# Order of the first value weights and of the last head pair in a stick-breaking attention layer

## The diff under test

- Loads: the weights of the first value group are issued after x tile 7, ahead of the core's own x rows (`x tile KT`) and of the first q and gate weights. Before, own rows, q and gate, values was the order.
- Weights are loaded and split in units of 1024 columns (512 KB), two each for q and gate and for values, with a semaphore of their own. VectorE makes all the `_lo` parts of them. Before, GpSimd made the heads of the first q and gate and value weights, and VectorE the tails.
- First steps: three value tiles run before the first `qg` step, and the later steps of pair 0 shift behind further value tiles.
- End: q, gate and K of the last pair run ahead of value tiles 4 to 7 of the last group, and its scores run between these. `out` starts after them, in the order 0 to 7. Three of the split output weights have other places.
- The reads of transposed weights and of the values' banks are steps of their own (`turn_read`, `o_read`); before, they came with `turn_w` and `values`.
- 36 warm-up matmuls in place of 16.

The diff, cut to its core:

```diff
--- before.py
+++ after.py
@@ -48,8 +48,7 @@
 W_SIZE = W_COLS[V_].stop
-HEADS = (slice(0, DM), slice(W_COLS[K_].start, W_COLS[K_].stop - 3 * P), slice(W_COLS[V_].start, W_COLS[V_].start + DM))
-TAILS = tuple(slice(head.stop, whole.stop) for head, whole in zip(HEADS, W_COLS))
+UNITS = tuple(tuple(slice(a, a + DM) for a in range(whole.start, whole.stop, DM)) for whole in W_COLS)
 PIECE_STARTS = (0, 2, 4)
@@ -69,12 +68,12 @@
 YB = PROJ
 X_BUFS = 4
-WARM_UP = 16
+WARM_UP = 36
 CHUNKS = 3
 V_READS = KT // 2
-OUT_ORDER = (0, 1, 3, 4, 5, 6, 2, 7)
+OUT_ORDER = tuple(range(PAIRS))
 STORES = (slice(0, HALF), slice(HALF, 3 * DM // 4), slice(3 * DM // 4, DM))
...
 def schedule():
-    steps = [("first", 0, 0), ("k_read", 0, 0), ("k_read", 0, 1), ("split_w", 2, K_), ("qg", 0, 0), ("qg", 0, 1),
-             ("v", 0, 0), ("turn_qg", 0, 0), ("split_w", 1, QG_), ("v", 0, 1), ("v_read", 0, 0), ("z", 0, 0),
-             ("z", 0, 1), ("v", 0, 2), ("z", 0, 2), ("k_read", 1, 0), ("k_read", 1, 1), ("v", 0, 3), ("v_read", 0, 1),
-             ("qg", 1, 0), ("qg", 1, 1), ("split_w", 2, QG_), ("v", 0, 4), ("turn_qg", 1, 0), ("v", 0, 5),
-             ("v_read", 0, 2), ("turn_w", 0, 0), ("v", 0, 6), ("turn_w", 0, 1), ("turn_w", 0, 2), ("v", 0, 7),
-             ("v_read", 0, 3), ("split_w", 1, V_)]
...
+    steps = [("first", 0, 0), ("k_read", 0, 0), ("k_read", 0, 1), ("own", 0, 0), ("split_w", 0, (QG_, 0)),
+             ("split_w", 0, (QG_, 1)), ("split_w", 2, (K_, 0)), ("v", 0, 0), ("v", 0, 1), ("v_read", 0, 0),
+             ("v", 0, 2), ("qg", 0, 0), ("qg", 0, 1), ("v", 0, 3), ("turn_qg", 0, 0), ("v_read", 0, 1),
+             ("split_w", 1, (QG_, 0)), ("split_w", 1, (QG_, 1)), ("v", 0, 4), ("z", 0, 0), ("z", 0, 1), ("v", 0, 5),
+             ("v_read", 0, 2), ("z", 0, 2), ("k_read", 1, 0), ("k_read", 1, 1), ("qg", 1, 0), ("qg", 1, 1),
+             ("split_w", 2, (QG_, 0)), ("split_w", 2, (QG_, 1)), ("v", 0, 6), ("turn_qg", 1, 0), ("turn_w", 0, 0),
+             ("turn_read", 0, 0), ("v", 0, 7), ("v_read", 0, 3), ("turn_w", 0, 1), ("turn_read", 0, 1),
+             ("turn_w", 0, 2), ("turn_read", 0, 2), ("split_w", 1, (V_, 0)), ("split_w", 1, (V_, 1))]
...
-    p = PAIRS - 1
-    steps += [("out", 0, 0), ("out", 1, 0), ("z", p, 0), ("z", p, 1), ("out", 0, 1), ("out", 1, 1), ("z", p, 2),
-              ("split_wo", 2, 0), ("out", 3, 0), ("out", 3, 1), ("out", 4, 0), ("turn_w", p, 0), ("split_wo", 7, 0),
-              ("out", 4, 1), ("turn_w", p, 1), ("residual", 0, 0), ("turn_w", p, 2), ("out", 5, 0), ("values", p, 0),
-              ("values", p, 1), ("gate", p, 0), ("out", 5, 1), ("out", 6, 0), ("out", 2, 0), ("out", 6, 1),
-              ("out", 7, 0), ("out", 2, 1), ("out", 7, 1)]
...
+    p, o, g = PAIRS - 1, PAIRS - 2, GROUPS - 1
+    steps += [("qg", p, 0), ("qg", p, 1), ("split_wo", 0, 0), ("split_wo", 1, 0), ("k", p, (0, 0)), ("turn_w", o, 0),
+              ("turn_read", o, 0), ("turn_qg", p, 0), ("k", p, (0, 1)), ("k_read", p, 0), ("turn_w", o, 1),
+              ("turn_read", o, 1), ("turn_w", o, 2), ("turn_read", o, 2), ("k", p, (1, 0)), ("split_wo", 3, 0),
+              ("k", p, (1, 1)), ("k_read", p, 1), ("split_wo", 4, 0), ("v", g, 4), ("z", p, 0), ("v", g, 5),
+              ("v_read", g, 2), ("z", p, 1), ("z", p, 2), ("split_wo", 2, 0), ("v", g, 6), ("split_wo", 5, 0),
+              ("turn_w", p, 0), ("v", g, 7), ("v_read", g, 3), ("turn_w", p, 1), ("split_wo", 6, 0), ("out", 0, 0),
+              ("out", 1, 0), ("values", o, 0), ("values", o, 1), ("turn_read", p, 0), ("turn_read", p, 1),
+              ("o_read", o, 0), ("o_read", o, 1), ("gate", o, 0), ("split_wo", 7, 0), ("out", 0, 1), ("out", 1, 1),
+              ("out", 2, 0), ("out", 2, 1), ("turn_w", p, 2), ("turn_read", p, 2), ("out", 3, 0), ("out", 3, 1),
+              *values(p), ("gate", p, 0), ("out", 4, 0), ("out", 4, 1), ("residual", 0, 0), ("out", 5, 0),
+              ("out", 5, 1), ("out", 6, 0), ("out", 7, 0), ("out", 6, 1), ("out", 7, 1)]
     return steps
...
-            elif n == 0:
-                engine.wait_ge(head_split[part], 1)
-                engine.wait_ge(tail_split[part], 1)
             else:
-                engine.wait_ge(w_split[part], n - GROUP + 1 if part == K_ else n)
+                engine.wait_ge(w_split[part], n - GROUP + 1 if part == K_ else len(UNITS[part]) * n + u + 1)
         def wo_parts(e):
...
                 before = GROUP - 1 if part == K_ and n == GROUP else n - 1
-                if before >= 0:
-
-                    wait_split(sp, part, before)
                 source = (w_qg, w_k, w_v)[part]
-                sp.dma_start(w_raw[:, W_COLS[part]], source[n]).then_inc(w_loaded[part], 16)
+                for u, cols in enumerate(UNITS[part]):
+                    if before >= 0:
+
+                        wait_split(sp, part, before, u)
+                    sp.dma_start(w_raw[:, cols], source[n, :, u * DM:(u + 1) * DM]).then_inc(w_loaded[part][u], 16)
...
                 sp.dma_start(x_raw[:, 0, cols], xT[0, :, cols]).then_inc(x0_loaded[h], 16)
             load_piece(1, 0)
-            for n in range(1, KT + 1):
+            for n in range(1, KT):
                 load_x(n)
                 if n in PIECE_AFTER:
                     for p in range(GROUP):
                         load_piece(p, PIECE_AFTER[n])
+            load_w(0, V_)
+            load_x(KT)
             load_w(0, QG_)
-            load_w(0, V_)
             sp.dma_start(ident[:, :], identity).then_inc(consts_loaded, 16)
...
@@ -407,8 +414,11 @@
             def keys(p, h, piece):
                 if piece == 0:
-                    wait_split(pe, K_, p)
-                    if p % GROUP or p == GROUP:
+                    wait_split(pe, K_, p, 0)
+                    if p == PAIRS - 1:
+
+                        pe.wait_ge(v_split, V_READS * (GROUPS - 1) + h + 1)
+                    elif p % GROUP or p == GROUP:
                         pe.wait_ge(v_split, V_READS * ((p - 1) // GROUP) + 2 + h + 1)
                     else:
...
@@ -420,17 +430,20 @@
             def project_v(g, kt):
-                if kt == 0:
-
-                    wait_split(pe, V_, g)
                 if kt in (0, 2):
                     pe.wait_ge(k_split, k_parts(GROUP * g, kt // 2))
                 elif kt in (4, 6):
                     pe.wait_ge(v_split, V_READS * g + kt // 2 - 1)
+                    if g == GROUPS - 1:
+
+                        pe.wait_ge(k_split, k_parts(PAIRS - 1, kt // 2 - 2))
                 at = kt % 2 * V_COLS
                 for k in range(KT):
+                    if kt == 0 and k % (KT // 2) == 0:
+
+                        wait_split(pe, V_, g, k // (KT // 2))
                     start = W_COLS[V_].start + k * V_COLS
                     for product in range(3):
                         x = (x_hi, x_hi, x_lo)[product][:, k, kt * P:(kt + 1) * P]
@@ -443,7 +456,6 @@
             def project_qg(p, piece):
                 if piece == 0:
-                    wait_split(pe, QG_, p)
                     if p == 0:
                         pe.wait_ge(x_lo_done, KT + 2)
...
-                    pe.wait_ge(k_split, k_parts(PAIRS - 1, h))
+                    pe.wait_ge(v_split, V_READS * GROUPS - 1 + h)
                 pe.wait_ge(gated_split, e + 1)
...
-                act.wait_ge(w_loaded[part], 16 * (n + 1 - (GROUP if part == K_ else 0)))
+            def w_high(n, part, u):
+
+                act.wait_ge(w_loaded[part][u], 16 * (n + 1 - (GROUP if part == K_ else 0)))
                 if part == QG_ and n:
                     act.wait_ge(qg_done, n)
                 elif part == K_:
                     act.wait_ge(k_done, 2 * (n if n > GROUP else 1))
                 elif part == V_ and n:
                     act.wait_ge(v_done, V_READS * n)
-                copy(w_hi[:, W_COLS[part]], w_raw[:, W_COLS[part]]).then_inc(w_hi_done[part], 1)
+                copy(w_hi[:, UNITS[part][u]], w_raw[:, UNITS[part][u]]).then_inc(w_hi_done[part], 1)
             def k_high(p, h):
...
-                elif e in (3, 4):
+                elif e == 7:
                     act.wait_ge(v_done, V_READS * GROUPS)
                 else:
+                    act.wait_ge(v_done, V_READS * (GROUPS - 1) + 2)
                     act.wait_ge(k_done, 2 * PAIRS - (0 if e == 2 else 1))
                 copy(wo_parts(e)[0], halves(wo_raw(e))).then_inc(wo_hi_done, 1)
...
             piece_high(1, 0)
-            for n in range(1, KT + 1):
+            for n in range(1, KT):
                 x_high(n)
                 if n in PIECE_AFTER:
                     for p in range(GROUP):
                         piece_high(p, PIECE_AFTER[n])
-            w_high(0, QG_)
-            w_high(0, V_)
+            for u in range(2):
+                w_high(0, V_, u)
             for step, p, i in STEPS:
                 if step == "split_w":
-                    w_high(p, i)
+                    w_high(p, *i)
+                elif step == "own":
+                    x_high(KT)
```

(111 more changed lines are left out.)

## What the kernel has to compute

```python
def stick_breaking_attention(q, k, v):          # for each block of queries
    z = einsum('bhqd,bhkd->bhqk', qb, kb) * scale
    past = arange(q1)[None, :] < arange(q0, q1)[:, None]
    log_1mb = where(past, log_sigmoid(-z), 0.0)
    rev_cs = cumsum(log_1mb, reverse=True)
    w = where(past, exp(log_sigmoid(z) + rev_cs - log_1mb), 0.0)
    out = einsum('bhqk,bhkd->bhqd', w, vb)

def hybrid_layer(x, w_in, w_out, ln_g, ln_b):
    q, k, v, g = split(einsum('bsd,de->bse', x, w_in), 4)
    o = stick_breaking_attention(heads(q), heads(k), heads(v))
    y = einsum('bse,ed->bsd', o * silu(g), w_out)
    return layer_norm(ALPHA * x + y, ln_g, ln_b)
```

## Where the time went without the edit

| | before |
|---|---|
| time, median of 3 runs | 299.28 us (284.83 to 304.9) |
| time of the profiled execution | 286.66 us |
| its span, slowest core (core 0) | 284.6 us (all cores 278.8 to 284.6) |
| granted TensorE clock, core 0 | 0.971 |
| busy PE / DVE / ACT / POOL | 93% / 59% / 47% / 12% |
| chain that ended last | PE 80%, DMA 9%, DVE 5%, ACT 2%, POOL 1% |
| value tiles (L438) | 768 matmuls, 218.5 us of PE busy time |
| keys (L384) | 336 matmuls, 129.8 us of PE busy time |

### Profiler output for the unedited kernel

One profiled execution on the slowest core, in us unless ns is written; L12 is line 12 of the kernel. 1 busy time (PEld: TensorE's weight loads), 2 busy tenths in 40 slices (PEclk: granted clock), 3 DMA queues, 4 the chain that ended last, 5 costly groups with the idle time before them and its releaser, 6 DMA issues.

```text
span 284.6 us, 4264 instructions; the slowest of 8 cores (278.8 to 284.6 us)
## 1 busy us (share of the span) xinstructions
PE 265.4 (93%) x1708; PEld 241.9 (85%) x1708; DVE 167.9 (59%) x242; ACT 133.6 (47%) x240; POOL 34.8 (12%) x40
## 2 busy tenths in 40 slices
PE   5799579999999999999999999999999999999690
PEld 4688379999888999988889999988889999888480
DVE  0345372985588953541896915353969546456936
ACT  2554545753557604431946315424657164447320
POOL 1440260000030130002001300001005000050000
PEclk9799959999999999999999999999999999999898
DMA  5996962406033200300342202100892003200002
GB/s 95 292 314 215 310 192 104 150 2 223 9 138 130 93 2 0 150 0 0 121 142 109 76 0 97 53 2 0 189 397 81 0 22 127 70 6 1 0 2 74
DMA packets 7219, 28.39 MB, mean 100 GB/s; under 512 B 800, under 2 KB 1696, under 8 KB 5664
## 3 DMA queue, kind: packets, MB, share of 16 engines
q1 hardware_dynamic: 7200, 28.12, 29.8%
HBM read 27.59 MB, written 0.52 MB: 99 GB/s over the span
## 4 chain that ended last, share of the span: by engine, by line
PE 80%; DMA 9%; DVE 5%; ACT 2%; POOL 1%; issue 1%; SPq 0%; DVEq 0%; ACTq 0%
PE ps L438 31%; PE ps L384 23%; PE ps L461 9%; DMA x_raw<-in_xT 6%; PE ps L537 5%; PE ps L498 4%; PE ps L514 4%; DMA w_raw<-in_w_qg 3%; PE ps L552 3%; DVE keep L818 1%; POOL w_lo L949 1%; ACT w_hi L593 1%; PE ps L475 1%; ACT x_hi L593 1%; DVE x_raw L911 1%
## 5 line engine op out<-in xcount | busy, mean ns | idle before, releaser
L438 PE MATMUL ps<-w_hi,x_hi 128*128 128x256 f32 x256 | 73.4, 287 | 0.0
L438 PE MATMUL ps<-w_hi,x_lo 128*128 128x256 f32 x256 | 72.6, 283 | 0.0
L438 PE MATMUL ps<-w_lo,x_hi 128*128 128x256 f32 x256 | 72.5, 283 | 0.0
L438 PEld LDWEIGHTS ps<-w_hi,x_hi 128*128 128x128 f32 x256 | 49.2, 192 | 0.3
L438 PEld LDWEIGHTS ps<-w_lo,x_hi 128*128 128x128 f32 x256 | 49.2, 192 | 0.4
L438 PEld LDWEIGHTS ps<-w_hi,x_lo 128*128 128x128 f32 x256 | 49.1, 192 | 0.0
L384 PE MATMUL ps<-x_hi,w_hi 128*128 128x512 f32 x112 | 43.8, 402 | 3.6 <-ACT x_hi L593 3.6
L384 PE MATMUL ps<-x_hi,w_lo 128*128 128x512 f32 x112 | 43.1, 395 | 0.0
L384 PE MATMUL ps<-x_lo,w_hi 128*128 128x512 f32 x112 | 42.9, 395 | 0.0
L593 ACT ACTIVATE w_hi<-w_raw 128x2048 fp32r<-128x2048 f32 (+3 forms) x26 | 35.9, 1389 | 7.4 <-DMA w_raw<-in_w_k 3.7
L774 DVE TENSOR_TENSOR w_lo<-w_raw,w_hi 128x2048 fp32r<-128x2048 f32 (+1 forms) x16 | 30.4, 1900 | 14.0 <-ACT w_hi L593 14.0
(11 more groups left out here) (98 smaller groups left out, 415.9 us busy)
## 6 DMA issues: line engine op xcount, KB each, us to landing
w_raw<-in_w_qg SPq DMA_DIRECT2D x8, 1024.0 KB, 4.9
w_raw<-in_w_v SPq DMA_DIRECT2D x4, 1024.0 KB, 6.7
w_raw<-in_w_out SPq DMA_DIRECT2D x8, 512.0 KB, 5.2
x_raw<-in_xT SPq DMA_DIRECT2D x7, 512.0 KB, 8.2
w_raw<-in_w_k SPq DMA_DIRECT2D x6, 512.0 KB, 5.5
x_raw<-in_xT SPq DMA_DIRECT2D x2, 256.0 KB, 6.8
x_raw<-in_xT_own SPq DMA_DIRECT2D x1, 512.0 KB, 6.1
x_raw<-in_ln_g SPq DMA_DIRECT2D x1, 512.0 KB, 6.7
```

The source lines that it names most:

```text
L438: mm = nc.tensor.matmul(ps[:, PROJ[kt // 2 % 2], at:at + V_COLS], x, w, start=(k == 0 and product == 0), stop=(k == KT - 1 and product == 2))
```

## Expected

The prediction took TensorE, busy 93% of the span, as the bound, with waits only near both ends. Start 6.5, warm-ups 1 and tail 3.5 sum to 11 us off 286.66: about 275.5 us, range 270 to 286.

## On the chip

The changed kernel takes 282.25 us, median of 4 runs (281.74 to 282.52). The kernel before took 284.83 and 284.73 us in two of its four runs; the other two, 299.28 and 304.9 us, were slow executions and are left out. The forecast was 11 us.

A forecast was written before the change was run, and what follows sets the result against it.

The forecast's parts named there:

- That step: At the start: second value unit split, first keys read, bank free at about 32 us; 6.5 of 7.4 us won.
- the hole: After the first key matmuls: TensorE's 4.8 us weights wait plus 2.6 us at reduced clock, 7.4 us in all.
- the value tiles ahead of q and gate: In the first steps: three value tiles cover the landing of the q and gate weights; no separate size given.
- the term for the warm-ups: Before the first key matmuls: 36 warm-ups keep TensorE busy almost until these; at most 1.3 us, counted as 1.
- the one for the tail: At the end: last pair's scores before the last value tiles hide its scans; 3.5 of about 4.1 us won.
- the clock of 0.84: In the tail: TensorE's second reduced clock there, counted as 1.2 us of the tail's about 4.1 us.
- The way to the other side: First keys' reads behind the second value unit and denser last pair open waits, then half clock: 290 us; slower 0.04.

## Looking back

### Why the prediction was wrong

It said faster, and its range of 270 to 286 us held the measured 282.25 us, but it forecast 11 us where 3.3 us came, and gave 0.85 to a gain of over 2% where 1.15% came. A small part of the miss in the time itself is its start: it took 11 us off 286.66 us, one traced execution, while two others took 284.83 and 284.73 us.

**The main cause.** The prediction held that the value weights would be split and the first keys read at about 32 us, just as the first key matmuls end, and counted 6.5 us as won there. That step failed. VectorE's stream has a wait for two constant tables in front of its first key read; the prediction named the splits as the only work ahead of that read and passed over this line. In the kernel before, the wait was hidden. In the changed one it ends with the landing of the 256 KB table at 34.9 us, VectorE idles 3.9 us, TensorE waits 2.4 to 4.2 us by core (1.3 to 4.8 us before), and the clock falls behind the wait: the three value tiles there took 11.43 us on the slowest core and 10.2 to 10.4 us on the others, where they take 8.8 us at full clock. So the new start won nothing: the keys of the third head pair (pair 2), the end of the first stage, begin at 70.6 us, mean of the cores, against 69.5 us before. With that one wait moved to the first scan, and nothing else, the spans of the cores at full clock fell from 279.8 to 274.1 us, and the first value tile started at 31.8 us, which is the 32 us of the prediction. Loading the tables earlier, with the wait in its place, took the wait at the first value tile away as well. The 7.4 us that the prediction gave the hole are those of the slowest core; in the mean of the cores the kernel before waited 3.0 us there and lost 1.2 us to the clock.

The 1.1 us lost in the first stage add up from the traces, as means over the cores: the first key matmuls end 0.8 us earlier; the wait behind them is 0.5 us longer, less 0.3 us that the kernel before waited at its first value tile; the matmuls behind it lose 0.4 us more to the clock; and a new wait at the transposes adds 1.3 us.

**A new wait not counted.** The prediction held that the value tiles ahead of q and gate cost nothing later on. The new order puts the first head pair's scores three value tiles further back and leaves two splits of 1.2 us in front of the reads of its transposed weights. VectorE was busy 12.08 of 13 us from 64 to 77 us on the slowest core, against 6.56 us before, and TensorE waited 1.26 us on every core. With the splits behind these reads, in addition to the moved wait, the spans fell by another 1.0 us. The kernel then took 276.17 us, where the kernel before takes 286.76 us on the same chip. That is 10.6 us, near the 11 us that were forecast: the gain that the prediction saw was there, behind the two waits that it left out. That the two numbers lie so close is in part luck: they come from different chips, and the term for the warm-ups was too high and the one for the tail too low, as told below.

**The warm-ups.** The prediction put 1 us on 20 more of them. The window behind them did get its full clock on the slowest core (1.00 against 0.76); on four of the eight cores it had been 1.00 before, too. But the first key matmuls end only 0.4 us earlier on the slowest core and 0.8 us in the mean. They wait for x tiles at times (0.3 us on the slowest core, up to 1.6 us on others). In the changed kernel even that ran into the wait for the table. With the wait moved, 36 warm-ups against 16 made 0.7 us of the mean span, with overlapping intervals of their ratios.

**The tail.** The prediction counted 3.5 us from hiding the last pair's scans behind value tiles. From pair 2's keys to the last matmul the changed kernel took 3.9 us less in the mean of the cores, and with the old tail put back into the changed kernel all of the gain was gone (ratio 1.0021 to the kernel before, on another chip). This part was right in mechanism and near in size, and it is the whole measured gain: 3.9 us less 1.1 us lost at the start are the 2.8 us by which the last matmul comes earlier on average. One of its readings was too high: it took 1.2 us from the clock of 0.84 in the window of 270 to 285 us. The last matmul of the kernel before ended at 277.4 us, and a clock granted behind it costs nothing; the changed kernel has 0.81 in that window with no hole in its tail.

**The way to the other side.** The prediction named the first keys' reads, queued behind the second value unit, as the danger. The wait did come at these reads, but for another reason: the second value unit's split ended at 31.0 us on the slowest core, the first key matmuls ended at 31.9 us, and without the wait for the tables the reads follow the split at once (they start at 30.3 to 31.2 us on the 8 cores). That unit cost nothing.

### What to carry to other kernels

When work is moved to an earlier place, list every wait that the consuming engines pass before it, those in front of a loop over steps too; a wait that covers a later need is free only as long as nothing earlier is urgent. Put each wait at the first instruction that needs it. Compare all cores at a common point of the work, not the slowest cores alone: here they hid that the new start was on average slower.

### What the runs showed of the hardware

A hole of TensorE does not always cost its clock, and its length alone does not set what it costs. In the kernel before, the 24 matmuls behind the hole took 3.1 us on the three cores with holes of 1.3 to 1.8 us, 4.5 to 4.6 us behind holes of 3.2 to 3.8 us, and 5.4 to 5.5 us behind 4.1 and 4.8 us. In the changed kernel, the 72 matmuls behind it took 10.4 us behind holes of 2.4 and 2.7 us and 10.3 us behind 4.2 us, where 8.8 us are their time at full clock; but they took 11.43 us behind one of 3.75 us, and 10.2 us behind one of 3.7 us.

Chips differ. On the one on which the kernel before took 289.8 us, every core of the four traced runs was granted 0.81 of its clock for a stretch of 15 to 31 us between 15 and 48 us, and moving the wait for the tables brought pair 2's keys 1.1 us forward. On the one on which it took 286.76 us, no core had 0.81 up to these keys, and it brought them 5.8 us forward. On the first the key matmuls ahead of the wait end later, at 33.4 us in the mean with the changed start against 31.9 us, so that less of the wait is left. What makes that chip differ is left open.

On the second chip a clock of 0.81 came later, and by pairs of cores. With the wait moved, cores 0 and 1 had it from about 70 to 230 us and took 293.6 and 293.7 us, while cores 2 and 3 of the same die kept 1.00 and took 273.7 and 274.5 us. With the two splits later as well, all 8 cores of the traced execution kept 1.00 from 8 us until their last matmul had ended.
